# Added TensorE products into an unread PSUM bank, at the head, in both layer tails and between the layers

**Trace summary.** The page is one execution under the profiler, slowest core; times in us unless marked ns, Lnnn a source line. Parts: engine busy times, 40 slices in busy tenths (PEclk is TensorE's granted clock), DMA queues, the critical chain, the costliest instruction groups (busy, mean ns, idle before and its releaser), DMA issues.

```text
span 1202.2 us, 17948 instructions
## 1 busy us (share of the span) xinstructions
PE 1049.9 (87%) x6864; PEld 748.9 (62%) x6864; DVE 428.6 (36%) x1364; ACT 215.5 (18%) x677; POOL 283.0 (24%) x445
## 2 busy tenths in 40 slices
PE   5999999969999788839999999999997999988860
PEld 4877778955555455528667686777884555545430
DVE  2235454342332222252242433435553234222226
ACT  2124441110000000011122233223300000000001
POOL 2513331021232121122021221221202322212213
PEclk9999999979999999969999999999988999999995
DMA  9222042368999999974321302144158999999965
GB/s 317 73 78 106 2 176 111 157 228 320 370 379 381 384 381 388 390 276 150 105 82 36 116 29 89 63 193 176 65 215 301 379 382 381 376 394 386 382 247 222
DMA packets 81240, 279.01 MB, mean 232 GB/s; under 512 B 9942, under 2 KB 36646, under 8 KB 63424
## 3 DMA queue, kind: packets, MB, share of 16 engines
q1 hardware_dynamic: 63440, 231.75, 51.6%
q0 software_dynamic: 15840, 34.92, 8.8%
q10 hardware_dynamic: 1872, 11.14, 2.5%
HBM read 265.51 MB, written 28.70 MB: 245 GB/s over the span
## 4 chain that ended last, share of the span: by engine, by line
PE 68%; DMA 20%; DVE 4%; SPq 3%; issue 2%; ACT 2%; POOL 1%; POOLq 0%; DVEq 0%; ACTq 0%
PE ps L1699 21%; DMA area<-in_w_up 16%; PE ps L1982 12%; PE ps L1691 10%; PE ps L1994 6%; PE ps L1966 3%; SPq L491 3%; PE ps L1707 2%; PE ps L2174 2%; DMA area<-in_w_a_qkv 1%; PE ps L1863 1%; PE ps L1675 1%; PE ps L2140 1%; PE ps L1878 1%; PE ps L1752 1%
## 5 line engine op out<-in xcount | busy, mean ns | idle before, releaser
L1982 PE MATMUL ps<-area 128*64 128x256 f32 x1040 | 254.5, 401 | 46.1 <-DMA area<-in_w_up 37.7
L1699 PE MATMUL ps<-area 128*128 128x256 f32 x1152 | 266.5, 385 | 3.6 <-issue 2.0
L1983 PE MATMUL ps<-area 128*64 128x256 f32 x1040 | 255.3, 402 | 0.0
L1699 PEld LDWEIGHTS ps<-area 128*128 128x128 f32 x1152 | 215.5, 192 | 34.6 <-issue 4.5
L1982 PEld LDWEIGHTS ps<-area 128*64 128x64 f32 x1040 | 144.8, 144 | 115.6 <-issue 54.8
L638 POOL DMA_INDIRECT y_scratch<-area,idx_i x64 | 65.0, 1015 | 374.6 <-DVE area L1414 331.1
L1983 PEld LDWEIGHTS ps<-area 128*64 128x64 f32 x1040 | 144.7, 144 | 0.0
L1994 PE MATMUL ps<-area 128*64 128x512 f32 x260 | 125.4, 604 | 1.1 <-DVE area L1407 0.8
L1399 DVE SCALAR_TENSOR_TENSOR area<-ps,area 64x256 f32<-64x256 f32 x64 | 31.4, 491 | 263.9 <-ACT area L909 263.9
L1995 PE MATMUL ps<-area 128*64 128x512 f32 x260 | 125.4, 604 | 0.0
L1691 PE MATMUL ps<-area 128*128 128x272 f32 x512 | 123.2, 395 | 0.0
(11 more groups left out here) (221 smaller groups left out, 1080.2 us busy)
## 6 DMA issues: line engine op xcount, KB each, us to landing
area<-in_w_gate SPq DMA_DIRECT2D x65, 1024.0 KB, 25.5
area<-in_w_up SPq DMA_DIRECT2D x65, 1024.0 KB, 25.7
area<-in_w_down SPq DMA_DIRECT2D x65, 1024.0 KB, 26.2
area<-in_w_b_qkv SPq DMA_DIRECT2D x12, 1024.0 KB, 7.9
area<-y_scratch ACTq DMA_DIRECT2D x8, 1024.0 KB, 8.0
area<-in_w_a_qkv SPq DMA_DIRECT2D x6, 1024.0 KB, 13.2
out<-area POOLq DMA_DIRECT2D x12, 512.0 KB, 3.5
area<-in_w_a_o SPq DMA_DIRECT2D x4, 1024.0 KB, 5.6
```

Of the source, the lines that this page charges most:

```text
L1699: ins = nc.tensor.matmul(ps[:r, bank, at_col:at_col + F], x[:, k, COL[t]:COL[t] + r], w[:, k, :], start=k == k0, stop=k == k1 - 1)
L1982: nc.tensor.matmul(ps[0:CAP, bank, 0:F], x[:, k, :], wg[:, k, :], start=k == 0, stop=k == KD - 1)
L1983: ins = nc.tensor.matmul(ps[CAP:P, bank, 0:F], x[:, k, :], wu[:, k, :], start=k == 0, stop=k == KD - 1)
```

**Timings so far.**

| what | before |
|---|---|
| time, median of 3 runs (lowest to highest) | 1202.94 us (1199.99 to 1203.72) |
| profiled execution: its own time, its span | 1204.02 us, 1202.2 us |
| TensorE products, busy | 1049.9 us (87%) |
| mean granted clock of TensorE | 0.952 |
| memory traffic over the span | 245 GB/s |
| TensorE idle ahead of the experts' products, waiting for `in_w_up` | 37.7 us |
| TensorE idle ahead of the turns, waiting for the normed rows (L1078) | 30.3 us |

**Computes.**

```python
for i in range(DEPTH):                       # 2
    h_n = rms_norm(h, norm_mix[i])
    h = h + (mixer_a if i == 0 else mixer_b)(h_n, ...)     # attention: q, k, v, softmax, output product
    h = h + hier_moe(rms_norm(h, norm_ffn[i]), ...)
y = rms_norm(h, norm_final)

def hier_moe(x):                             # 4 groups x 8 experts, w_gate, w_up 1024x256, w_down 256x1024
    gate = top1_group(x) * top2_in_group(x)  # from two small products with router weights
    return sum(gate[:, e] * (silu(x @ w_gate[e]) * (x @ w_up[e])) @ w_down[e] for e in experts)
```

**Change tried.** A helper `keep_up(n)` issues n products of 128x128 by 128x256 in f32 on the constants (at the head on the first loaded tile of `hid`) into bank 7, start and stop set, which nothing reads before it is written again. Its calls stand at the head behind the landing of the first tile, in the tail of both layers between the last tile's products, and between the layers behind three signals: the last expert's rows evicted, the rows scattered, the first tile's rows read back. No product, wait or load of before is taken out.

```diff
+        def keep_up(n, x=None):
+
+            x = cst if x is None else x
+            for _ in range(n):
+                nc.tensor.matmul(ps[:, 7, 0:F], x[:, 0:P], x[:, P:P + F], start=True, stop=True)
+
...
+        pe.wait_ge(tile_in[0], 16)
+        keep_up(22, hid[:, 0, :])
         flips(0, 0)
         flips(0, 1)
         for t in range(NT):
...
         route_slots(0, 3)
         flips(1, 4)
+        keep_up(2)
         logits(0, 4)
+        keep_up(8)
         route_before(0, 4)
         route_counts(0)
+        keep_up(1)
         route_slots(0, 4)
+        keep_up(18)
...
+        pe.wait_ge(ye_sb, NE)
+        keep_up(16)
+        pe.wait_ge(scat[1], NE // 2 * 16)
+        keep_up(16)
+        pe.wait_ge(tile_in[0], 32)
+        keep_up(20)
         flips(2, 0)
         flips(2, 1)
         for t in range(NT):
...
         route_slots(1, 2)
         route_before(1, 3)
         flips(3, 4)
+        keep_up(2)
         logits(1, 4)
+        keep_up(6)
         route_slots(1, 3)
         route_before(1, 4)
         route_counts(1)
+        keep_up(1)
         route_slots(1, 4)
+        keep_up(18)
         moe(1)
```

**Predicted.** It took TensorE at half clock to be on the path where the change acts, later expert stages to be bound by the weight stream. Gains 3.0 + 3.0 + 1.7 + 1.2 = 8.9 us; forecast 1194.5 us, from 1189 to 1200.

**Effect.** New time over old: 1.0021, so close to no change.

| | before | with the change |
|---|---|---|
| time, median of 20 runs (lowest to highest) | 1202.67 us (1199.67 to 1204.04) | 1204.24 us (1202.72 to 1207.62) |
| ratio to before, 95% interval | | 1.0021 (1.0014 to 1.0027): slower |
| profiled execution: its own time, its span | 1204.02 us, 1202.2 us | 1204.16 us, 1202.3 us |
| mean granted clock of TensorE | 0.952 | 0.974 |

The forecast was 1194.5 us, faster; the kernel became slower by 0.2% (the medians are 1.57 us apart), with TensorE's clock higher. In the forecast's own terms that is within 0.3%, to which it gave 0.13. The profiled execution of before is one of its longer ones (1204.02 us against a median of 1202.67), so the two spans hide the difference.

The account below looks back on a forecast made before the run.

Parts of the forecast that it names:

- the added products cost nothing because they fit: Tail and between layers: 18 products take 4.0 us in a gap of 5.76, 52 take 11.4 us in one of 16.20.
- The price of one product: Added 128x256 products at clock 1.00: 7.07 / 32 = 0.22 us each.
- The strongest case against: Clock falls anyway: products at 0.44 us overrun, three places lose about 6 us, 1209 us; slower by over 0.3% had 0.06.
- Between the layers: Eight turns at full clock gain about 0.9 us, the first products behind them some 0.8: 1.7 us.
- The first expert: Its 16 pairs of gate and up products take 3.5 us instead of 5.9: 2.4 us gained in each layer.
- The routing products: Last tile's small products in each tail, at half speed before: perhaps 0.6 us gained a tail.
- The head: First 32 products took 9.37 us against 7.07; part of the 2.3 us is weight wait, so 1.2 us counted.
- a lead passes through the experts: Expert stages: the load at 272.38 us waits for the first expert's products, so earlier TensorE there shifts the whole weight stream.

**Why the prediction was wrong.**

The main cause of the slower time (1204.24 against 1202.67 us, ratio 1.0021) is that the 52 added products between the layers run for 22.7 us in a wait of 16.2 us, and hold up the second layer's turns. These groups alone, put into the kernel before, made it 0.28% slower (1205.2 us); with the last of them cut from 20 products to 1, the rest of the change kept, the ratio fell from 1.0021 to 0.9994. The step that failed is that the added products cost nothing because they fit: each was priced at 0.22 us and took 0.437. The gains it was to protect were also smaller than forecast: with products of half the width, which no longer overran, the ratio to before was 0.9998 (0.9983 to 1.0014), where the forecast had 8.4 us or 0.7% (its terms sum to 8.9).

**The price of one product: wrong by a factor of two.** The prediction took 7.07 us for 32 records as 32 products, 0.22 us each, and from this that 52 of them (11.4 us) fit between the layers and 18 (4.0 us) into a gap of 5.76 us. The 32 are records, two for each product in f32: the program issues 16 products there. The trace of the change has 104 records for 52 products, in 22.71 us, 0.437 us each at a granted clock of 1.00, and 7.99 us for the 18. The code and the trace of before together already showed this: eight steps along the width of 1024 for two weight blocks are 16 products. The Trainium skill, FP8 and Floating Point Precision, TensorE Precision Notes, has true f32 take four passes through the array; as an estimate from that page of the Trainium skill, 4 x 256 columns, one a cycle at 2.4 GHz, are 427 ns, and the trace's 437 agrees.

**The strongest case against was named with the wrong cause.** The prediction saw overruns only if the clock fell, and 1209 us then; 0.44 us was its price of a product at half the clock. The clock held at 1.00 behind these groups, and that price came all the same. Of the 7.8 us by which the first turns came late (530.3 to 538.1), 3.3 were lost at the end of the stretch (34.38 us, against 31.06 before): the turns no longer had to wait for VectorE one by one, and they and the first products behind them ran at the full clock.

**Between the layers there was little to gain even with groups that fit.** The prediction gave 1.7 us to the full clock there. That gain was not seen, though no run held the full clock through this stretch without an overrun. With products of half the width, which end 2.2 us ahead of the turns, the stretch from the last expert's last product to the second layer's second run of products took 31.17 us, and without any 31.06 (before) and 31.34. The chain of waits of the kernel before shows why: the second tile's turns wait for VectorE, whatever the first tile's clock (start, length, what).

```profile
526.57 1.30 DVE hid L1516
...
532.18 1.28 DVE area L1078
533.46 1.21 DVE hid L1516
...
534.70 1.28 DVE hid L1517
535.98 1.21 DVE area L1078
...
537.23 1.97 PE ps L1675 x8
```

**The first expert: right in size, and mostly given back.** The prediction gave 2.4 us a layer to its gate and up products at the full clock. From the start of the first turned rows to the load behind these products it was 272.38 - 264.51 = 7.87 us, and with the change 270.76 - 265.10 = 5.66: 2.2 us gained. But the 18 products ahead of them ended 1.5 us after the rows could have been there. Cut to 11 they left a wait of 1.48 us, the clock had a mean of 0.71 from 265 to 270 us, and the same stretch took 7.02 us: the gain was lost there instead. With the change tail 1 gained 0.8 us in all, tail 2 0.2 us. Only the half-width groups hit the place in tail 1: they left 1.22 us, the clock stayed up, and tail 1 took 22.22 us against 24.50 before.

**The routing products: faster, but not on the path.** The prediction gave 0.6 us a tail to the last tile's routing products at the full clock. In the first tail the list of rows was written (L1356, VectorE) 11.44 us after the load at the tail's start before (at 247.88 us) and 10.88 us after it with the change (at 247.03 us), so 0.56 us did come there. But GpSimd's first gather (L632) waited for the write of the rows to memory, and began 13.16 and 13.23 us after that load (two lines of before, then two with the change):

```profile
259.32 0.24 DVE L1356 TENSOR_SCALAR idx_i<-area,cst 128x32 int32<-128x32 f32 x1
261.04 1.05 POOL L632 DMA_INDIRECT area<-hn_scratch,idx_i  x1 [10.07 <-DMA hn_scratch<-hid]
...
257.91 0.24 DVE L1356 TENSOR_SCALAR idx_i<-area,cst 128x32 int32<-128x32 f32 x1
260.26 1.05 POOL L632 DMA_INDIRECT area<-hn_scratch,idx_i  x1 [10.15 <-DMA hn_scratch<-hid]
```

With the last groups cut to 11, where none overran in this tail, the first gathered rows were turned 16.60 us after the load, against 16.63 us before.

**The head: a price read from one trace.** The prediction read 9.37 against 7.07 us for the first products as in part a loss to the half clock and in part a wait for the second weight block, and counted 1.2 us as gain. The trace shows no such wait: TensorE was busy all through these products. The kernel with the groups between the layers alone, with nothing added at its head, ran the same first products in 7.14 us. Its stretch from their start to the load at 152 us took 132.71 us, as in the kernels with a full-width head group (132.69 to 132.71); the trace of before had 134.93. Which of the two is usual without a head group two traces can't show. The Trainium skill, TensorE: Matmul & The Clock Gate, What's actually happening, says that the point where the clock rises varies from run to run of the same kernel; these two traces, of kernels with the same instructions there, bear it out, 2.2 us apart. The stretch also leaves out what the head group costs: with the change it ran from 4.67 to 16.7 us, when the turns could have begun near 12.4 us (12.39 before), and the first weight product began at 17.98 to 18.94 us in the five kernels with this group, against 17.23 and 17.77 without one. Counted from the first instruction, the load went out at 150.7 to 151.7 us with the group and at 150.5 and 152.2 us without, so no gain is shown.

**That a lead passes through the experts: right, as far as tested.** The prediction had the weight stream start behind the first expert's products, so that an earlier first expert shifts it whole. The test was a delay: with the first expert held back by 9.5 us the kernel took 8.5 us longer than with the change, 1212.8 us, though TensorE waits 33.8 us for weights in these stages. For small leads the traces agree: with tail 1 between 22.22 and 24.68 us the experts behind it took 242.9 to 243.9 us in the six other changed kernels, in no order with it (244.35 before).

One small thing stays open: with half-width products the two tails were 2.4 us shorter than before in the one trace, of an execution of 1198.79 us, and the times of all of them show 0.2 us less (2.0 less to 1.7 more).

**What to carry to other kernels.**

Price a filler (work added only to keep an engine busy) in the same program's own records, and count how many records one call becomes: an f32 product here makes two. Such work, put into a wait of an engine that runs in program order, must end before the wait does, at the clock it creates. Here a group that ended late cost its overrun, groups that left waits of 1.48 to 2.32 us lost the clock they were meant to hold, and one that left 1.22 us kept it; these are single traces and no rule, but a fixed count has a narrow place to land. Ask first whether the engine is what ends the wait: where another engine paces the next steps, a faster clock gains nothing.

**What the runs showed that was not expected.**

- The granted clock fell in a stretch in which TensorE was busy throughout: 870 to 873 us with the change, 3.00 us busy of 3.00 at 0.50. Ahead of it stood the router's small products of tail 2, and it covers eight transposes and the first of the output products behind them. The stretch from the last score products of the second layer to the last router product took 60.4 us there and 60.3 us in one other kernel, and 58.7 to 58.8 us in the six that ran the same instructions without this fall: 1.6 us, in two of eight traces. What decides it is not shown. It is not what made the change slower: the kernel with the groups between the layers alone was 0.28% slower and has no such fall in its trace.
- At the launch the records show a granted clock of 1.00 while the transposes run at about half speed: 16 took 3.68 us behind the idle head, and 1.94 us behind the head group. The spacing of the instructions tells the clock there, not the record.
